# Expert-row gathers written out with their own index columns, and dots that read the token rows from PSUM

**Profile.** How to read it: one execution, slowest core, us unless ns; L and a number is a source line. 1 busy time by engine, 2 the same in 40 slices (tenths; PEclk the granted TensorE clock), 3 DMA queues, 4 the chain that set the end, 5 groups by cost and what they waited for, 6 DMA issues and landing times.

```text
span 6039.3 us, 37643 instructions
## 1 busy us (share of the span) xinstructions
PE 2782.9 (46%) x7984; PEld 1265.2 (21%) x7999; DVE 3503.2 (58%) x6785; ACT 654.0 (11%) x1638; POOL 3220.2 (53%) x2884
## 2 busy tenths in 40 slices
PE   7746668016147227227453788205305426306226
PEld 1433434002013112113212443102102113102002
DVE  6042431897873674664626651697893566874664
ACT  1111311001011001001000221001001101001001
POOL 0000000577776577775325640377775777777776
PEclk9768569559569659668776898658758868759669
DMA  5231011689889899989567872389888999889999
GB/s 207 77 75 49 1 42 63 222 286 332 306 308 347 254 327 345 337 317 351 216 229 264 304 256 77 116 287 321 306 303 296 328 372 358 299 302 346 343 322 332
DMA packets 462308, 1543.63 MB, mean 256 GB/s; under 512 B 48604, under 2 KB 62044, under 8 KB 457772
## 3 DMA queue, kind: packets, MB, share of 16 engines
q0 software_dynamic: 368640, 1342.34, 62.7%
q1 hardware_dynamic: 93512, 199.50, 9.6%
HBM read 1529.38 MB, written 12.29 MB: 255 GB/s over the span
## 4 chain that ended last, share of the span: by engine, by line
PE 25%; DMA 23%; DVE 19%; POOL 15%; issue 15%; ACT 1%; POOLq 1%; SPq 1%; DVEq 0%; ACTq 0%
POOL arena L1765 14%; DMA arena<-in_peer_v_dram,arena 10%; DVE arena L1807 8%; DMA arena<-in_peer_u_dram,arena 5%; PE ps L1611 4%; PE ps L1884 4%; PE ps L1885 3%; PE ps L662 3%; DMA arena<-in_ada_w_dram 2%; PE ps L772 2%; PE ps L314 2%; PE ps L811 1%; DMA arena<-in_odd_w_in_dram 1%; PE ps L1185 1%; POOL arena L1758 1%
## 5 line engine op out<-in xcount | busy, mean ns | idle before, releaser
L1765 POOL DMA_INDIRECT arena<-in_peer_u_dram,arena x1280 | 1669.6, 1304 | 733.4 <-issue 338.2
L1807 DVE CUSTOM_DVE_ANT_0 arena<-arena 128x1024 f32<-128x1024 f32 x1280 | 1532.3, 1224 | 449.1 <-DMA arena<-in_peer_u_dram,arena 369.8
L1765 POOL DMA_INDIRECT arena<-in_peer_v_dram,arena x1280 | 1375.2, 1074 | 621.7 <-issue 297.1
L1884 PE MATMUL ps<-arena 128*128 128x512 f32 x1280 | 745.7, 666 | 1601.0 <-ACT arena L1877 1135.6
L1896 DVE SCALAR_TENSOR_TENSOR arena<-arena 128x1024 f32<-128x1024 f32 x640 | 822.3, 1285 | 867.7 <-DMA arena<-in_peer_v_dram,arena 832.3
L1758 POOL COPY arena<-arena 128x8 uint32 (+1 forms) x320 | 175.4, 548 | 1450.2 <-DVE arena L1731 1448.9
L1885 PE MATMUL ps<-arena 128*128 128x512 f32 x1280 | 687.9, 620 | 0.0
L1884 PEld LDWEIGHTS ps<-arena 128*128 128x128 f32 x1280 | 208.2, 198 | 2034.1 <-DMA arena<-in_peer_v_dram,arena 741.5
L1877 ACT ACTIVATE arena<-arena 128x128 f32<-128x128 f32 x640 | 252.8, 401 | 1300.0 <-PE ps L1885 1298.9
L1885 PEld LDWEIGHTS ps<-arena 128*128 128x128 f32 x1280 | 255.3, 199 | 330.4 <-issue 330.4
L1611 PE MATMUL ps<-arena 128*128 128x512 f32 (+1 forms) x1024 | 292.0, 446 | 62.7 <-DMA arena<-in_peer_w_q_dram 62.7
(11 more groups left out here) (231 smaller groups left out, 2602.1 us busy)
## 6 DMA issues: line engine op xcount, KB each, us to landing
arena<-in_ada_w_dram SPq DMA_DIRECT2D x24, 2048.0 KB, 9.6
arena<-in_peer_w_q_dram SPq DMA_DIRECT2D x16, 2048.0 KB, 15.6
arena<-in_peer_u_dram,arena POOLq DMA_INDIRECT x1280, 6.1
arena<-in_peer_v_dram,arena POOLq DMA_INDIRECT x1280, 6.2
arena<-in_even_w_in_dram SPq DMA_DIRECT2D x8, 2048.0 KB, 17.2
arena<-mod_rows SPq DMA_DIRECT2D x8, 1536.0 KB, 7.6
arena<-in_odd_w_in_dram SPq DMA_DIRECT2D x6, 2048.0 KB, 14.3
arena<-s_in SPq DMA_DIRECT2D x4, 2048.0 KB, 12.6
```

The costliest lines, as they stand in the source:

```text
L1765: nc.gpsimd.indirect_dma_start(out=ring[:, j, :], out_offset=None, in_=table, in_offset=bass.IndirectOffsetOnAxis(ap=islot[:, parity, j:j ...
L1807: nc.vector.tensor_tensor_reduce(ring[:, j, :], ring[:, j, :], h[:, t, :], 1.0, 0.0, ALU.mult, ALU.add, kept).then_inc(u_used, 1)
L1884: nc.tensor.matmul(ps[:, BANKS], diag[:, q % DIAGS], ring[:, j, 0:512], start=False, stop=False)
```

**Starting point.**

| what | value |
|---|---|
| time, median of 3 runs | 6025.14 us (6024.88 to 6026.42) |
| the profiled execution: time, span | 6041.13 us, 6039.3 us |
| busy: VectorE, GpSimd, TensorE, ScalarE | 3503.2, 3220.2, 2782.9, 654.0 us |
| v gathers (L1765), VectorE's share of the v sums (L1896) | x1280, mean 1074 ns; x640, mean 1285 ns |
| dots (L1807) | x1280, mean 1224 ns |
| a gather, median from issue to landing | 6.1 us (u), 6.2 us (v) |
| GpSimd's wait for routing (L1731) ahead of index copies | 1448.9 us |
| chain of waits, by engine | TensorE 25%, DMA 23%, VectorE 19%, GpSimd 15%, issue 15% |

**Computes.**

```python
idx = jnp.take_along_axis(cidx, pos, axis=-1)          # (t, 8, 16)
gate = jax.nn.softmax(best, axis=-1)
def chunk(args):
    xc, ic, gc = args                                  # 128 tokens
    a = jax.nn.gelu(jnp.einsum('td,thkd->thk', xc, jnp.take(u_tab, ic, axis=0)))
    return jnp.einsum('thk,thkd->td', gc * a, jnp.take(v_tab, ic, axis=0))
```

**Change tried.** The index copies and their semaphores go, and so does the loop: 128 gathers per table and tile are written out one by one, and each takes its index column straight from the routing result. The routing of layer 1 no longer waits for the index copies. At the start of each tile ScalarE copies the tile's token rows into PSUM banks 6 and 7, once these are read out and the tile is routed; VectorE waits for that, and its dots take their second operand from there. TensorE zeroes the two banks for the v sums only after the last dot.

```diff
--- before.py
+++ after.py
@@ -1535,8 +1535,10 @@
 
         slot_in = [sem(f"expert_row_in{j}") for j in range(RING)]
         u_used, v_used, diag_ready = sem("u_rows_used"), sem("v_rows_used"), sem("diagonals_ready")
-        staged, w_staged, granted = sem("indices_staged"), sem("weights_staged"), sem("slots_granted")
+        w_staged = sem("weights_staged")
         acc_used, w_granted = sem("v_rows_added"), sem("weights_space_granted")
+        h_banks = ps[:, BANKS:BANKS + 2, :].rearrange("p b n -> p (b n)")
+        h_copied = count("h_in_banks")
         dots_kept, sum_done, sum_read = count("dots_kept"), count("expert_sum_done"), count("expert_sum_read")
         ring = view("RING", 0, RING * D).rearrange("p (j d) -> p j d", j=RING)
         expert = view("PEER", 0, 640).bitcast(U32).rearrange("p (t n) -> p t n", t=NT)
@@ -1545,7 +1547,6 @@
         w_all = view("PEER", 1408, 128)
         diag = view("PEER", 1536, DIAGS * P).rearrange("p (s n) -> p s n", s=DIAGS)
         aslot = view("PEER", 2176, 2 * RING)
-        islot = view("PEER", 2208, 2 * RING).bitcast(U32).rearrange("p (s n) -> p s n", s=2)
         wslot = view("PEER", 2240, 2 * RING).rearrange("p (s n) -> p s n", s=2)
         peer_rounds, peer_tiles, tiles_summed = [0], [0], [0]
 
@@ -1708,8 +1709,6 @@
             def _(dve):
                 v = nc.vector
 
-                if l:
-                    dve.wait_ge(staged, (ORDER.index(t) + 1) * 2 * ROUNDS)
                 link(dve, dve_did, v.tensor_scalar(e1f, e1f, 128.0, float(l * EXPERTS), ALU.mult, ALU.add))
                 link(dve, dve_did, v.tensor_tensor(e1f, e1f, e2f, ALU.add))
                 link(dve, dve_did, v.tensor_copy(expert[:, t], e1f))
@@ -1748,37 +1747,23 @@
             else:
                 pool.wait_ge(acc_used, r * len(DVE_ROWS) + (DVE_ROWS.index(j) + 1))
 
-        def gather_rounds(table, t, first, first_round, later, later_round, ready):
-
+        def gather_rows(table, t, first, first_round, later, later_round, ready):
 
             s0 = peer_rounds[0]
             peer_rounds[0] += ROUNDS
-
-            def one_round(pool, r, parity, wait_of):
-                nc.gpsimd.tensor_copy(islot[:, parity], expert[:, t, bass.ds(r * RING, RING)]).then_inc(staged, 1)
-                for j in range(RING):
-                    if j == 0:
-                        pool.wait_ge(staged, r + (s0 + 1))
-                        pool.sem_inc(granted, 1)
-                    wait_of(j)
-                    pool.sem_inc(granted, 1)
-                    nc.gpsimd.indirect_dma_start(out=ring[:, j, :], out_offset=None, in_=table,
-                                                 in_offset=bass.IndirectOffsetOnAxis(ap=islot[:, parity, j:j + 1], axis=0)
-                                                 ).then_inc(slot_in[j], 16)
 
             @block.gpsimd
             def _(pool):
                 pool.wait_ge(*ready)
-
-                def first_wait(j):
-                    if first is not None:
+                for n in range(HK):
+                    r, j = n // RING, n % RING
+                    if r:
+                        later(pool, j, r - 1 + later_round)
+                    elif first is not None:
                         first(pool, j, first_round)
-                one_round(pool, 0, 0, first_wait)
-                one_round(pool, 1, 1, lambda j: later(pool, j, later_round))
-                with pool.Fori(1, ROUNDS // 2) as i:
-                    for parity in range(2):
-                        one_round(pool, i * 2 + parity, parity,
-                                  lambda j, parity=parity: later(pool, j, i * 2 + (parity - 1 + later_round)))
+                    nc.gpsimd.indirect_dma_start(out=ring[:, j, :], out_offset=None, in_=table,
+                                                 in_offset=bass.IndirectOffsetOnAxis(ap=expert[:, t, n:n + 1], axis=0)
+                                                 ).then_inc(slot_in[j], 16)
             return s0
 
         tables = [I["peer_u"].rearrange("l e d -> (l e) d"), I["peer_v"].rearrange("l e d -> (l e) d")]
@@ -1792,8 +1777,23 @@
                 next(beside)
             k = peer_tiles[0]
             peer_tiles[0] += 1
-            s_u = gather_rounds(tables[0], t, v_free if k else None, ROUNDS * k - 1, u_free, ROUNDS * k, routed[l, t])
-            s_v = gather_rounds(tables[1], t, u_free, ROUNDS * (k + 1) - 1, v_free, ROUNDS * k, routed[l, t])
+            s_u = gather_rows(tables[0], t, v_free if k else None, ROUNDS * k - 1, u_free, ROUNDS * k, routed[l, t])
+            s_v = gather_rows(tables[1], t, u_free, ROUNDS * (k + 1) - 1, v_free, ROUNDS * k, routed[l, t])
+            if k:
+                banks_read = sum_read.now()
+
+            @block.scalar
+            def _(act):
+                if k:
+                    act.wait_ge(*banks_read)
+                act.wait_ge(*routed[l, t])
+                for b in range(2):
+                    nc.scalar.copy(ps[:, BANKS + b], h[:, t, b * 512:(b + 1) * 512]).then_inc(*h_copied.up())
+            h_ready = h_copied.now()
+
+            @block.vector
+            def _(dve):
+                dve.wait_ge(*h_ready)
             alone = object()
             done = False
 
@@ -1804,7 +1804,7 @@
 
             def dot(dve, j, arrival, kept):
                 dve.wait_ge(slot_in[j], arrival)
-                nc.vector.tensor_tensor_reduce(ring[:, j, :], ring[:, j, :], h[:, t, :], 1.0, 0.0, ALU.mult, ALU.add,
+                nc.vector.tensor_tensor_reduce(ring[:, j, :], ring[:, j, :], h_banks, 1.0, 0.0, ALU.mult, ALU.add,
                                                kept).then_inc(u_used, 1)
             n = 0
             while n < HK and not done:
@@ -1902,8 +1902,7 @@
 
             @block.tensor
             def _(pe):
-                if k:
-                    pe.wait_ge(*sum_read.now())
+                pe.wait_ge(u_used, HK * (k + 1))
                 for b in range(2):
                     nc.tensor.matmul(ps[:, BANKS + b], zero_w, zeros, start=True, stop=False)
             n, step = 0, RING
```

**After the run.** Faster: a run takes 6.2% less time than it did.

The changed kernel takes 5648.98 us (median of 4 runs, 5642.95 to 5655.16) against 6025.01 us beside it: a ratio of 0.9378, 95% interval 0.9361 to 0.9394, so 376 us or 6.2% less. The profiled execution took 5645.68 us (span 5643.9 us).

The account below looks back on a forecast made before the run. The prediction took GpSimd's issue of gathers to bound nine of ten tiles, with the DMA engines next. Its sum was 6025 - 420 (nine tiles) + 15 (ScalarE copies) = 5620 us, leaned to 5600 us, range 5400 to 5780 us.

Parts of the forecast that it names:

- GpSimd sets the pace: Over nine of ten tiles GpSimd's issue of gathers sets the pace; VectorE and TensorE mostly wait for rows.
- A gather stands still while a dot with two SBUF operands runs; with one operand in PSUM it takes about 0.95 us, 450 us less: u gathers: mean 1304 ns, 1.90 us if started during a dot; PSUM operand brings 0.95 us, 0.35 x 1280 = 450 us.
- Copy and gap cost 1.5 us per round, 480 us: Each round of eight gathers pays a 0.55 us index copy and 0.98 us gap after it; removal gives 320 x 1.5 = 480 us.
- About half arrives, because the DMA engines come next: a tile of 417 us becomes 370 us, 420 us over nine: Of some 840 us in nine tiles, DMA engines let 420 us through: gathers average about 1.42 us, 9 x 47 us.
- The tiles with routing give most of this too: Tiles with routing beside them are close to VectorE's limit, but give most of the 47 us per tile too.
- the 47 us: Gain expected in each of nine tiles, from about 417 us to some 370 us.
- Two ScalarE copies ahead of each tile, 15 us: Cost against the gain: two ScalarE copies ahead of each tile's dots, about 1.5 us x 10 = 15 us.
- The written-out program keeps GpSimd waiting for instructions, 6150 us: Strongest way to slower: instruction waits while DMA engines are full, 0.5 us more per gather, about 6150 us; slower had chance 0.04.

**Why the prediction was right, and where its terms were off.**

It forecast 5600 us, 5400 to 5780, faster; the kernel took 5649 us. The main cause of the 376 us is that GpSimd, which set the pace of the gathers in nine of ten tiles, needs less time for each, through two changes of similar weight. The dots' operand in PSUM gives 142 us: with that one operand put back in SBUF the kernel took 5806 us. The index copies with the waits, increments and loop around them give 181 us: with all of these put back the kernel took 5839 us. Each is worth some 51 us more where the other is not made (193 and 233 us). The overlap lies in the u halves: over nine tiles the operand alone shortens them by 234 us, the copies and loop alone by 90 us, and both together by 268 us.

- **GpSimd sets the pace.** Right. Its waits for slots that dots had to free rose from 256 to 744 us: it moved from the limit to waiting.
- **A gather stands still while a dot with two SBUF operands runs; with one operand in PSUM it takes about 0.95 us, 450 us less.** Right in mechanism and size: 1304 to 956 ns, 446 us. The rule in the Trainium skill, page "SBUF — State Buffer", section "Who interferes with whom", is that a VectorE instruction with two SBUF inputs contends with a GpSimd instruction that reads SBUF, and the page "GPSIMD Engine Reference", section 8 "Key points", says the same of the shared interfaces. By that rule a PSUM operand frees GpSimd, and the trace agrees: putting the operand back in SBUF gave 1344 ns.
- **Copy and gap cost 1.5 us per round, 480 us.** Too large, and the naming was off. The copy of 0.55 us and the gap of 0.98 us stand in the trace, but 0.30 us lies between any two gathers and stays when the copy goes: 1.23 us per round, an estimate of 394 us from these rows. And the prediction put the gap down to the copy. With copies but without loop and increments the gap was 0.27 us; with the increments back, and still no loop, 0.91 us. Two semaphore increments behind the copy's wait, which nothing waits for, made two thirds of it and cost 61 us of the time, give or take 28.
- **About half arrives, because the DMA engines come next: a tile of 417 us becomes 370 us, 420 us over nine.** The difference came near, 43 us per tile (385 us over nine, in two profiled executions that lie 395 us apart), but with some luck, as neither level is in the traces: the nine tiles took 449 us each before and 406 us after, 1.59 us per gather and not 1.42. The step that missed is the engine that comes next. The prediction had VectorE mostly waiting for rows, but in the first u half of layer 1 it was busy for 205 of 233 us before and is for 197 of 210 us now; with dots over half the columns that half took 176 us, with half the bytes per gather 207 us. Over the whole kernel the dots over half the columns gave 189 us and half the bytes 72 us, so VectorE is the larger brake. The DMA engines hold single u halves: the last one, at 410 GB/s, by 6 us, and one with other loads beside it by 31 us (204 to 173 us). Their 72 us is a net figure, as the v halves became longer in that run.
- **The tiles with routing give most of this too.** True of their mean and not of each: seven tiles gave 36 us on average, three quarters of the 47 us, but from 23 us (VectorE busy for 209 of 234 us in that u half before) to 58 us. The last two, with little beside the dots, gave 76 and 57 us.
- **The v halves** were not told apart in the prediction. They gained 111 us, all of it from copies, increments and loop: with only the dots' operand back in SBUF they took 1739 us, the changed kernel 1744 us, with only copies and loop back 1869 us. Their own collisions, with VectorE's multiply-and-add that reads two operands from SBUF, remain at 1059 ns per gather.
- **Two ScalarE copies ahead of each tile, 15 us.** Too large, and no row stood behind the 1.5 us. In the last tile both together took 1.11 us, beside the first of two VectorE instructions of 1.23 us, and the first dot started 0.47 us after the second of those, against 0.28 us before. It is so in seven tiles; in the other three the copies are done before the first rows land. That makes some 1.4 us for ten tiles.
- **The written-out program keeps GpSimd waiting for instructions, 6150 us.** It did not happen: the gap between two gathers is 0.30 us as before, and there were 98 packets of one instruction queue against 93. No row stood behind its 0.5 us per gather.

The forecast lies 49 us under the time. Its sum was 5620 us; the 20 us that it leaned below this had no reason given, and the other 29 are that 376 us arrived in all where the sum had 405.

**What to carry to other kernels.**

When GpSimd issues the DMAs that a kernel lives on, look at its gathers beside VectorE's instructions in the timeline: a long gather that ends with a fixed rest (here some 0.8 us) after a VectorE instruction is standing still for it, and one operand moved to PSUM ends that at no cost to VectorE. Count every small instruction between two gathers, a semaphore increment that nobody waits for included. And ask, tile by tile, which engine comes next: here the same repair was worth 76 us in a tile whose u half had VectorE busy for 176 of 230 us, and 23 us in one where it was busy for 209 of 234.

**What the runs showed of the hardware that was not expected.**

- A semaphore increment on GpSimd is free or dear by where it stands: one ahead of each gather left the gap at 0.30 us, two behind the wait for GpSimd's own copy lengthened it from 0.27 to 0.91 us. Which of the two does it, and why only there, stays open.
- The contention goes one way here. The gathers wait for the dots, but over all 1280 dots of the kernel before the length ran from 1204 to 1301 ns (median 1224), the 813 among them that started while a gather was under way included: none was stretched. The Trainium skill, page "SBUF — State Buffer", section "SBUF: two separate sides", calls the shared pair an exclusive lock that whichever starts first holds for its whole instruction; the half of it that concerns GpSimd agrees with a gather of 1.99 us that began just after a dot with two SBUF operands, the other half does not show in these dots.
- Fewer bytes can make a stretch longer: with half the bytes per gather the last v half took 190 us for 176, with 440 of 1280 v gathers above 1.2 us, against 189. Nearly all of the long ones ran beside a VectorE instruction with two SBUF operands, and started earlier in it than before.
- Gathers of 4 KB rows from HBM, with a 2 MB store beside them, ran at 410 GB/s over a whole half of 168 us (398 GB/s for the gathers alone).
